# Token-ordered attention output, later vector work, weighted projection steps, six draining banks, a final norm by halves

**Trace summary.** How to read it: one execution, slowest core, us unless ns; L and a number is a source line. 1 busy time by engine, 2 the same in 40 slices (tenths; PEclk the granted TensorE clock), 3 DMA queues, 4 the chain that set the end, 5 groups by cost and what they waited for, 6 DMA issues and landing times.

```text
span 1204.2 us, 18668 instructions; the slowest of 8 cores (1195.8 to 1204.2 us)
## 1 busy us (share of the span) xinstructions
PE 1106.2 (92%) x6504; PEld 580.4 (48%) x6504; DVE 514.6 (43%) x738; ACT 495.4 (41%) x909; POOL 85.1 (7%) x170
## 2 busy tenths in 40 slices
PE   2899998988998898899999998899999999999994
PEld 1475674644576444444444444344444444444442
DVE  2646337577552775453334867421221222122221
ACT  3543446567664676732222887411111111111111
POOL 2011300000000000001000000011111010000000
PEclk9899999999999998999999999999999999999997
DMA  9943221012201331326401843164455220143321
GB/s 213 264 87 83 63 36 27 11 18 27 36 1 19 48 59 18 88 74 101 71 1 13 276 151 120 19 105 70 79 80 87 36 36 1 74 136 106 105 88 53
DMA packets 32490, 89.73 MB, mean 75 GB/s; under 512 B 3856, under 2 KB 3984, under 8 KB 32016
## 3 DMA queue, kind: packets, MB, share of 16 engines
q0 software_dynamic: 18720, 36.31, 19.2%
q1 hardware_dynamic: 13680, 52.24, 13.4%
HBM read 105.97 MB, written 18.87 MB: 104 GB/s over the span
## 4 chain that ended last, share of the span: by engine, by line
PE 74%; ACT 9%; DVE 7%; issue 5%; DMA 4%; ACTq 0%; DVEq 0%; SPq 0%; POOL 0%; POOLq 0%
PE ps L174 64%; PE ps L171 10%; ACT arena L185 9%; DMA arena<-x 4%; DVE arena L188 3%; DVE arena L191 2%; DVE ps L188 0%; DVE arena L198 0%; ACT arena L256 0%; ACTq L68 0%; PE ps L177 0%; DVEq L68 0%; DVE arena L202 0%; SPq L211 0%; ACT L256 0%
## 5 line engine op out<-in xcount | busy, mean ns | idle before, releaser
L174 PE MATMUL ps<-arena 128*128 128x512 bf16 (+2 forms) x4616 | 983.6, 366 | 44.9 <-ACT arena L185 27.0
L174 PEld LDWEIGHTS ps<-arena 128*128 128x128 bf16 x4616 | 436.9, 99 | 537.0 <-issue 87.8
L185 ACT ACTIVATE arena<-ps 128x512 bf16<-128x512 f32 (+4 forms) x592 | 371.6, 635 | 616.8 <-PE ps L174 508.6
L188 DVE TENSOR_TENSOR arena<-ps,arena 128x512 bf16<-128x512 f32 (+3 forms) x300 | 219.0, 744 | 346.0 <-PE ps L174 299.3
L171 PE MATMUL ps<-arena 128*128 128x256 bf16 (+3 forms) x1632 | 187.5, 254 | 13.9 <-DVE ps L188 10.5
L188 DVE TENSOR_TENSOR arena<-arena 128x512 bf16<-128x512 bf16 (+2 forms) x224 | 129.0, 577 | 149.9 <-ACT arena L185 137.3
L171 PEld LDWEIGHTS ps<-arena 128*128 128x128 bf16 x1632 | 131.9, 109 | 38.5 <-issue 21.5
L185 ACT ACTIVATE arena<-arena 128x1 f32<-128x1 f32 (+3 forms) x168 | 89.7, 541 | 51.6 <-DMA arena<-x 27.4
L191 DVE SCALAR_TENSOR_TENSOR arena<-ps,arena 128x1024 f32<-128x1024 f32 x32 | 41.0, 1282 | 117.8 <-ACT arena L185 117.6
L188 DVE TENSOR_TENSOR ps<-ps,arena 128x512 f32<-128x512 f32 x96 | 67.2, 700 | 10.0
L191 DVE SCALAR_TENSOR_TENSOR arena<-arena 128x1024 bf16<-128x1024 f32 x32 | 40.9, 1279 | 32.4 <-DMA arena<-gains 16.2
(11 more groups left out here) (21 smaller groups left out, 67.6 us busy)
## 6 DMA issues: line engine op xcount, KB each, us to landing
arena<-x SPq DMA_DIRECT2D x32, 512.0 KB, 7.1
y<-arena SPq DMA_DIRECT2D x32, 512.0 KB, 3.2
arena<-y SPq DMA_DIRECT2D x16, 512.0 KB, 4.6
arena<-w_qk POOLq DMA_DIRECT2D x24, 256.0 KB, 3.8
arena<-w_fg POOLq DMA_DIRECT2D x22, 256.0 KB, 3.8
arena<-w_fu POOLq DMA_DIRECT2D x22, 256.0 KB, 4.5
arena<-w_fd POOLq DMA_DIRECT2D x11, 512.0 KB, 6.5
arena<-w_gt POOLq DMA_DIRECT2D x16, 256.0 KB, 5.2
```

Of the source, the lines that this page charges most:

```text
L174: tk.op("pe", lambda e: e.matmul(out, lhsT=lhsT, rhs=rhs, start=start, stop=stop), reads, writes, mark)
L185: tk.op("act", lambda e: e.activation(out=out, in_=in_, func=func, **kw), reads, writes)
L188: tk.op(eng, lambda e: e.tensor_tensor(out=out, in0=in0, in1=in1, op=op), reads, writes)
```

**Timings so far.**

| | before |
|---|---|
| median of 3 runs (range) | 1206.05 us (1203.34 to 1229.63) |
| the profiled execution | 1205.76 us, span 1204.2 us |
| TensorE busy | 1106.2 us, 92% |
| VectorE busy | 514.6 us, 43% |
| ScalarE busy | 495.4 us, 41% |
| chain that ended last: TensorE, ScalarE, VectorE | 74%, 9%, 7% |
| 300 to 350 us: TensorE busy | 46.20 us of 50 |
| 450 to 500 us: TensorE busy, granted clock | 44.44 us of 50, 0.93 |
| 600 to 650 us: TensorE busy | 50.00 us of 50 |
| 750 to 800 us: TensorE busy | 42.85 us of 50 |

**Computes.**

```python
h = rms_norm(x, norm_mix_pre)
u_pool, q, k, v, g_pool, g_attn = split(h @ w_in)          # 512, 1536, 1536, 1536, 1024, 1024
y_pool = pool_mixer(u_pool, w_grp, scale) @ w_pool_br       # centred means minus self
q, k = apply_rope(q), apply_rope(k)                         # 24 heads of 64
for g, (window, dil) in enumerate(((128, 1), (512, 4), (2048, 16))):   # 8 heads each
    s = q_g @ k_g.T / 8 on keys t + j*dil, |j| <= 64 steps
    o_g, lse_g = softmax(s) @ v_g, logsumexp(s)
o_attn = sum(softmax over g of lse_g * o_g)                 # (S, 512)
y_attn = o_attn @ w_attn_br
mix = (sigmoid(g_pool) * y_pool + sigmoid(g_attn) * y_attn) @ w_out
x = x + rms_norm(mix, norm_mix_post)
h2 = rms_norm(x, norm_ffn_pre)
f = (silu(h2 @ w_ffn_gate) * (h2 @ w_ffn_up)) @ w_ffn_down  # width 2816
x = x + rms_norm(f, norm_ffn_post)
```

**Modification.** The attention output is kept in the column order that PSUM has (class, quarter, position), so that the closing Ln and product of `emit_norm` read and write plain rows. The merge stage reads that buffer with strides in the 128 matmuls of the attention branch, and its gate product reads PSUM with strides. Mask products are emitted 4 units of the program's clock later and closing products 6 units later, through a list of held operations. The projection steps get a weight of 1.5 around the groups where a slot closes and 0.875 elsewhere. While the output projection drains, the early feed-forward tiles go over four and then six banks. The final norm squares and scales each half of 512 columns when that half is done, takes the gain before the reciprocal root, and joins the last scaling and the residual in one instruction; the last tile is also stored in halves.

```diff
--- before.py
+++ after.py
@@ -395,7 +395,18 @@
 
             clock = [0.0]
 
+            held = []
+
+            def later(lag, fn, tag=None):
+                held.append((clock[0] + lag, fn, tag))
+                held.sort(key=lambda h_: h_[0])
+
+            def flush_held(upto):
+                while held and held[0][0] <= upto:
+                    held.pop(0)[1]()
+
             def flush_R(lag=0.0):
+                flush_held(clock[0])
                 while pendR and pendR[0][5] + lag <= clock[0]:
                     k, q_, outs, res, _, _ = pendR.pop(0)
                     MM(bank(k), rotR, qs[q_], start=False, stop=True, reads=(("qs", q_), "smbf"), writes=(("ps", k),),
@@ -648,7 +659,8 @@
                 else:
                     nt = NT if g == 0 else 4
                     m0 = g * 1024 + (0 if tl[0] % nt == 0 else (512 if tl[-1] % nt == nt - 1 else 256))
-                TT(PT[p_], PT[p_], masks[:, m0:m0 + 512], ALU.mult, reads=(("PT", p_), "C1m"), writes=(("PT", p_),))
+                later(4.0, lambda: TT(PT[p_], PT[p_], masks[:, m0:m0 + 512], ALU.mult, reads=(("PT", p_), "C1m"),
+                                       writes=(("PT", p_), ("PTm", i))))
 
             dn_i = [0]
 
@@ -657,13 +669,12 @@
                 drow = slice(64 - 64 * hh, 128 - 64 * hh)
                 d_ = dn_i[0] % 2
                 dn_i[0] += 1
-                ACT(den[d_][orow, :].rearrange("p (a b) -> p a b", b=4),
-                    bank(c)[drow, :].rearrange("p (b a) -> p a b", b=4), AF.Ln, reads=(("ps", c),), writes=(("den", d_),))
+                while any(h_[2] == d_ for h_ in held):
+                    flush_held(held[0][0])
+                ACT(den[d_][orow, :], bank(c)[drow, :], AF.Ln, reads=(("ps", c),), writes=(("den", d_),))
                 ACT(den[d_][orow, :], den[d_][orow, :], AF.Exp, reads=(("den", d_),), writes=(("den", d_),), scale=-1.0)
-                TT(oattnT[orow, jp, :].rearrange("p (a b c) -> p c a b", b=4, c=4)[:, c, :, :],
-                   bank(c)[orow, :].rearrange("p (b a) -> p a b", b=4),
-                   den[d_][orow, :].rearrange("p (a b) -> p a b", b=4), ALU.mult,
-                   reads=(("ps", c), ("den", d_)), writes=(("oat", jp, hh),))
+                later(6.0, lambda: TT(oattnT[orow, jp, c * 512:(c + 1) * 512], bank(c)[orow, :], den[d_][orow, :],
+                                       ALU.mult, reads=(("ps", c), ("den", d_)), writes=(("oat", jp, hh),)), d_)
 
             def emit_PV(i):
                 jp, hh, g, tl = groups[i]
@@ -671,6 +682,10 @@
                 s_ = w % 4
                 need(("w", w), i)
                 p_ = live.pop(i)
+                while ("PTm", i) not in tk.lastw:
+                    flush_held(held[0][0])
+                if g == 0 and tl[0] == 0:
+                    flush_held(1e9)
                 W = 512 // len(tl)
                 for m, n in enumerate(tl):
                     lh = Vf[s_][:, (n * 2 + jp % 2) * 192 + hh * 64:(n * 2 + jp % 2) * 192 + hh * 64 + 128]
@@ -753,6 +768,9 @@
             todo = sorted(jobs, key=lambda j_: (j_[1], j_[2]))
             rels = sorted(set(j_[0] for j_ in jobs))
 
+            def wt(i):
+                return 1.5 if i >= 14 and i % 20 in (17, 18, 19, 0) else 0.875
+
             def pace(i):
                 if i < 14:
                     return 18.4
@@ -760,8 +778,8 @@
                 if i >= NG:
                     return 2.0
                 for r in [r_ for r_ in rels if r_ > i] + [NG]:
-                    best = min(best, 8.0 * sum(1 for j_ in todo if j_[0] < r) / (r - i))
-                return max(best, 2.0)
+                    best = min(best, 8.0 * sum(1 for j_ in todo if j_[0] < r) / sum(wt(q_) for q_ in range(i, r)))
+                return max(best * wt(i), 2.0)
 
             Wpb = bfv(O_WV, 2048).rearrange("p (g d) -> p g d", g=4)
             mixedT2 = bfv(O_QK + 3072, 4096).rearrange("p (g t) -> p g t", g=4)
@@ -852,7 +871,8 @@
                 kA, kB = [2 * (ab_i[0] % 2), 2 * (ab_i[0] % 2) + 1]
                 ab_i[0] += 1
                 for j in range(4):
-                    MM(bank(kB), Wab[:, j, dc * 128:(dc + 1) * 128], oattnT[:, j, tsl], start=(j == 0),
+                    oj = oattnT[:, j, :].rearrange("p (c b a) -> p c b a", c=4, b=4)[:, :, :, tb * 32:(tb + 1) * 32]
+                    MM(bank(kB), Wab[:, j, dc * 128:(dc + 1) * 128], oj, start=(j == 0),
                        stop=(j == 3), reads=("Wab", ("oat", j, 0), ("oat", j, 1)), writes=(("ps", kB),),
                        mark=(j == 3))
                 for g in range(4):
@@ -864,7 +884,12 @@
                     t_ = n % 4
                     if n in raw:
                         ACT(sg[s_], sg[s_], AF.Sigmoid, reads=(("sg", s_),), writes=(("sg", s_),))
-                    TT(tt_[t_], bank(kk), sg[s_], ALU.mult, reads=(("ps", kk), ("sg", s_)), writes=(("tt", t_),))
+                    if o_ == 0:
+                        TT(tt_[t_], bank(kk), sg[s_], ALU.mult, reads=(("ps", kk), ("sg", s_)), writes=(("tt", t_),))
+                    else:
+                        abc = lambda v_: v_.rearrange("p (a b c) -> p a b c", b=4, c=4)
+                        TT(abc(tt_[t_]), bank(kk).rearrange("p (c b a) -> p a b c", c=4, b=4), abc(sg[s_]), ALU.mult,
+                           reads=(("ps", kk), ("sg", s_)), writes=(("tt", t_),))
                 TT(msumT[:, dc, tsl], tt_[(2 * idx) % 4], tt_[(2 * idx + 1) % 4], ALU.add,
                    reads=(("tt", (2 * idx) % 4), ("tt", (2 * idx + 1) % 4)), writes=(("ms", dc, tb),))
             DUMP("msumT", msumT[:, 0, :], tuple(("ms", 0, tb) for tb in range(4)))
@@ -992,6 +1017,12 @@
                 for stg, fn in reversed(list(enumerate((p4_s1, p4_s2, p4_s3, p4_s4, p4_s5, p4_s6)))):
                     if 0 <= t - stg < NT:
                         fn(t - stg)
+                if t == NT:
+                    fbanks[0] = [0, 1, 6, 7]
+                    fb_i[0] = 0
+                if t == NT + 1:
+                    fbanks[0] = [2, 3, 0, 1, 6, 7]
+                    fb_i[0] = 0
                 if early and t >= 9 + 4 * early[0][1]:
                     fin[0] = ffn(*early.pop(0), True)
             if fin[0]:
@@ -1024,44 +1055,60 @@
             yield
             xring3 = [f32v(O_HT + i * 1024, 1024) for i in range(4)]
             tile3 = [f32v(O_HT + 4096 + i * 1024, 1024) for i in range(4)]
-            tk.inherit(tuple(("xr3", i) for i in range(4)) + tuple(("tile", i) for i in range(4)), HT_ALL)
+            tk.inherit(tuple(("xr3", i) for i in range(4)) + tuple(("tile", i, q_) for i in range(4) for q_ in range(2)), HT_ALL)
             p5 = {}
 
             def p5_x(i):
                 DMA("sp", "z%d" % (i % 4), xring3[i % 4], y[i * 128:(i + 1) * 128, :], reads=(("y", i),),
                     writes=(("xr3", i % 4),))
 
+            HF = (slice(0, 512), slice(512, 1024))
+
             def p5_s1(i):
                 kb = (i % 4) * 2
+                t_, o_ = (2 * i) % 4, (2 * i + 1) % 4
+                k = stat_i[0] % 14
+                stat_i[0] += 1
+                st = stat[:, k * 4:(k + 1) * 4]
+                rst = tuple(("stat", k, q_) for q_ in range(4))
+                tk.op("pool", lambda e: e.memset(st[:, 0:2], 0.0), (), (("stat", k),) + rst)
                 for half in range(2):
                     for f in range(NF):
-                        MM(bank(kb + half), hid[f][:, i * 128:(i + 1) * 128], Wd[:, f, half * 512:(half + 1) * 512],
+                        MM(bank(kb + half), hid[f][:, i * 128:(i + 1) * 128], Wd[:, f, HF[half]],
                            start=(f == 0), stop=(f == NF - 1), reads=(("hid", f, i // 4), "Wd"),
                            writes=(("ps", kb + half),), mark=(f == NF - 1))
-                ta = (2 * i) % 4
-                pres = (("ps", kb), ("ps", kb + 1))
-                rs, rr = rstd_act(bank(kb, 2), pres, tile3[ta], (("tile", ta),))
-                p5[i] = dict(rs=rs, rr=rr, kb=kb, ta=ta, tb=(2 * i + 1) % 4)
+                    ACT(tile3[o_][:, HF[half]], bank(kb + half), AF.Square, reads=(("ps", kb + half), rst[half]),
+                        writes=(("tile", o_, half), rst[half]), accum_out=st[:, half:half + 1])
+                    if half == 0:
+                        TS(st[:, 2:3], st[:, 0:1], 1.0 / D, EPS, ALU.mult, ALU.add, reads=(rst[0],), writes=(rst[2],))
+                    TT(tile3[t_][:, HF[half]], bank(kb + half), g3[:, HF[half]], ALU.mult, reads=(("ps", kb + half), ("C1g", 2)),
+                       writes=(("tile", t_, half),))
+                tk.op("act", lambda e: e.activation(out=st[:, 3:4], in_=st[:, 1:2], func=AF.Ln, bias=st[:, 2:3], scale=1.0 / D),
+                      (rst[1], rst[2]), (rst[3],))
+                ACT(st[:, 3:4], st[:, 3:4], AF.Exp, reads=(rst[3],), writes=(rst[3],), scale=-0.5)
+                p5[i] = dict(rs=st[:, 3:4], rr=rst[3], t_=t_, o_=o_)
 
             def p5_s2(i):
                 d_ = p5.pop(i)
```

(20 more changed lines are left out.)

**Outcome.** Faster: a run takes 1.1% less time than it did.

| | before | after |
|---|---|---|
| median of the runs | 1206.05 us of the first 3 | 1191.99 us of 4 (1190.81 to 1192.83) |
| the profiled execution's span | 1204.2 us | 1189.3 us |
| TensorE busy | 1106.2 us, 92% | 1099.0 us, 92% |
| VectorE busy | 514.6 us, 43% | 501.0 us, 42% |
| ScalarE busy | 495.4 us, 41% | 499.4 us, 42% |

The ratio of after to before is 0.9894, with an interval of 0.987 to 0.9918: on 1206.05 us that is 12.8 us less (9.9 to 15.7). Two of the four runs of the kernel before were disturbed (1229.63 and 1232.62 us), as was a first run of the token order alone further down (1323.4 us), and they are left out of every comparison.

What follows compares the result with a forecast made beforehand. The prediction took TensorE to bound the kernel nearly everywhere, so only its idle time could be won: 11 us in attention, 7 in draining, 2 at the end, zero in the merge, sum 20 us, giving 1186 us, range 1174 to 1200 us.

Steps and rivals of the forecast that it cites:

- TensorE waited 33.9 us, and a third of it comes back: 11 us: Attention stage: TensorE waits 19.4 us for ScalarE, 10.3 and 4.2 for VectorE; a third is won, 11 us.
- ScalarE's Ln, Exp and exponentials stay: Attention stage: this ScalarE work remains after the change; named as a limit on the gain, without a size.
- The closing product falls from 1.30 to about 0.7 us: Attention stage, VectorE: a plain closing product takes about as long as other products from PSUM, four per slot.
- Later masks and closings let the rotary products pass, and extra steps fill the closings: Attention stage: rotary products no longer wait behind masks; extra projection steps fill TensorE at slot closings; within the 11 us.
- Six banks return 7 of 9.5 us: Draining output projection: TensorE's gaps before early tiles, waiting for banks 6 and 7, sum near 9.5 us; 7 return.
- Halves save 2 us at the end: Final norm: of 4.66 us behind the last matmul, squaring half and scaling half with the residual joined saves 2 us.
- The merge stage, with strided products from PSUM, counts as zero: Merge stage: TensorE stays fully busy; strided products may take 1.30 us, but VectorE has room, so no change.
- The slow way: late masks fall behind rotary products, and the product with V waits 56 us: Attention: waits in a quarter of 160 groups, behind 1.4 us rotary pairs, give 1242 us; slower by over 2%: 0.06.

Runs made afterwards that it cites:

- token order alone: The kernel before with only plain closing products and strided merge-stage reads; masks, closings and steps as before: 1199.36 us, attention stage 441.4 us.
- even steps: The changed kernel with step weight 1.0 everywhere in place of 1.5 and 0.875: 1197.00 us, attention stage 442.7 us.

**Why the prediction had the side right and the size wrong.**

The kernel became faster by 12.8 us where 20 us were forecast; its 1191.99 us lies within the stated range of 1174 to 1200 us. The shortfall is in the attention stage, which the change shortened by 2.8 us (445.3 to 442.5 us, medians of eight cores) and not by 11. The main cause is that the waits taken from VectorE went to ScalarE. Within that stage TensorE's waits for VectorE fell from 15.9 to 8.1 us, those for ScalarE rose from 23.5 to 30.0 us, and the median of their sum fell by only 1.0 us, from 39.2 to 38.2.

- **TensorE waited 33.9 us, and a third of it comes back: 11 us.** This step failed. The list of waits named VectorE for 14.5 of these 33.9 us, but such a list names only the engine that came last. With VectorE's work shortened and moved, 7.8 us of waits went from it and 6.5 us came back as waits for ScalarE, which worked through Ln, Exp, exponentials and copies at the same spots. The rest of the 2.8 us is, by estimate, some 1.9 us of less time at half of TensorE's clock (the median core stood at 0.50, 1.2 GHz, for 11.9 us of the stage before and for 6.8 us after), which the forecast did not have and which may be luck.
- **ScalarE's Ln, Exp and exponentials stay.** The forecast said so and gave it no price. With Ln and Exp left out, the attention of the changed kernel fell from 442.5 to 423.4 us, and TensorE's waits for ScalarE from 30.0 to 13.0 us. With Ln and Exp kept but read by no one, the stage stayed at 442.8 us, so it is their time in ScalarE's queue that counts, not VectorE's wait for their result. They explain most of what passed to ScalarE: with them left out of both kernels, 5.6 us of waits went from VectorE and only 1.8 us came back. Even so the change was then worth 4.3 us in the attention, not 11: a third of the waits was too much in either case.
- **The closing product falls from 1.30 to about 0.7 us.** Right: it took 687 ns. The token order alone, in the kernel before, brought the stage to 441.4 us, 3.9 us less (2.3 us of it when the time at half clock is taken off). It accounts for all of the attention's gain.
- **Later masks and closings let the rotary products pass, and extra steps fill the closings.** Both brought nothing that shows. The waits for VectorE were 9.5 us with the token order alone and 8.1 us with all of it. But the changed kernel with masks and closings issued at once took 441.4 us for the stage, with even steps 442.7 us, and with all of it 442.5 us. The extra steps bring two key copies on ScalarE per key tile, into the queue that TensorE waits for; that this is why they did not help was not tried.
- **Six banks return 7 of 9.5 us.** While the output projection drains, TensorE waited for early tiles to empty two banks. The mechanism was right and the size too large: 5.2 us. The gaps had 9.6 us (2.38, 3.44, 0.43, 1.44 and 1.88), and 4.3 us are left (1.02, 0.48 and 2.81). The two longer ones stand in front of the transposes, which wait for VectorE's normalised rows, and more banks did not remove them.
- **Halves save 2 us at the end.** Right, in two parts: from the last square to VectorE's last instruction 4.66 us became 3.01, and what follows the last instruction, with the store in halves, 10.8 us became 10.2. The stage of feed-forward and final norm fell by 2.3 us.
- **The merge stage, with strided products from PSUM, counts as zero.** Right: it took 149.6 us before and 149.4 us after.
- **The slow way: late masks fall behind rotary products, and the product with V waits 56 us.** It did not come about: TensorE's waits for VectorE's masks were 0.6 us before and 1.7 us after.

The stages sum to 10.5 us. The start in front of them does not have the rest: 58.0 us before and 58.2 after. The medians leave out the cores that ran longer. As the mean of eight cores the span fell by 11.9 us, 3.6 of them in the attention, and the kernel's time counts the core that ends last: in the profiled execution before, that was one whose attention took 450.9 us. What stays open is how much of the attention's gain is the clock. Taken off by estimate, the stage went from 440.4 to 439.5 us, and the cores of either execution differ by 2 us or more from each other in that figure.

**What to carry to other kernels.**

A list of waits names what ended a gap, not what the gap is worth. Before crediting an engine's relief, look in the timeline at what the next engine does at the same spots; afterwards, add up the waits for all engines over the stage, before and after. Where an in-order engine both closes one job and empties buffers for the next, count its queue per period, and ask what extra work put there brings for that queue. And before crediting 2 or 3 us to a change, compare the time that each execution stood at half of TensorE's clock.

**What the runs showed of the hardware.**

VectorE's strided reads of PSUM cost nothing here, where the prediction had allowed 1.30 us for each. The gate product of the merge stage, from the groups by form of VectorE, first before (520 to 655 us):

```profile
L188 DVE TENSOR_TENSOR arena<-ps,arena 128x512 f32<-128x512 f32 x57 | 36.8, 686 | 76.9 <-PE ps L174 73.8 <-ACT arena L185 3.1
```

and then after (515 to 650 us), where half of them step through PSUM 128 floats at a time:

```profile
L188 DVE TENSOR_TENSOR arena<-ps,arena 128x512 f32<-128x512 f32 x57 | 36.7, 686 | 76.8 <-PE ps L174 73.8 <-ACT arena L185 3.1
```

The old closing product read PSUM with the same step and took 1.30 us; it also wrote every fourth bf16 element, which the new one does not. So the write, at a step of 8 bytes, is the likely cost; it was not tried alone. The Trainium skill, on the page "SBUF — State Buffer" under "Door 1: The DMA port swizzle", says that consecutive accesses to one 16-byte line of SBUF reach full bandwidth when there are at least two of them. A step of 8 bytes gives two, so by that rule the write would have been free. The two lengths, 1300 and 687 ns, speak against that here, as far as they can without the write by itself.

The cores of one execution differ by more than the change won in the attention, and most of that is TensorE's granted clock. Before, four of them took 445.0 to 445.1 us for that stage and stood at half clock (0.50, 1.2 GHz) for 10.2 to 13.6 us of it. The one with the lowest clock (0.979 over the span, the others 0.983 to 0.986) took 450.9 us and stood there for 23.8 us.
